# Staging slots of the gate and projection pieces, the place of one spatial weight, and two orders on VectorE in the last step

## What was changed

Gate piece 7 goes to slot 4 instead of 7, the two projection pieces (`ple`) swap slots 3 and 7, and the sample's spatial weight (`wss`) goes to slot 7 instead of 4. It is now loaded after all the other pieces, and the load of the transposed x for tile 5 waits for gate piece 7. The casts of gate pieces 4, 5 and 6 stand one place earlier on their engines, that of `wss` later. In the last step VectorE adds the bias of the spatial gating before it normalises the retention's output, and adds the second half of the residual sum of tile 15 right behind the first.

```diff
--- before.py
+++ after.py
@@ -53,10 +53,10 @@
 for _k in range(8):
     PIECES.append(("out", _k, [6, 8, 9, 3, 5, 6, 4, 8][_k], "AAADADAD"[_k]))
 for _k in range(8):
-    PIECES.append(("gate", _k, [3, 5, 6, 4, 7, 3, 6, 7][_k], "PA"[_k % 2]))
+    PIECES.append(("gate", _k, [3, 5, 6, 4, 7, 3, 6, 4][_k], "PA"[_k % 2]))
 for _k in range(2):
-    PIECES.append(("ple", _k, 3 + 4 * _k, "A"))
-PIECES.append(("wss", 0, 4, "D"))
+    PIECES.append(("ple", _k, 7 - 4 * _k, "A"))
+PIECES.append(("wss", 0, 7, "D"))
 PI = {(_n, _c): _i for _i, (_n, _c, _s, _e) in enumerate(PIECES)}
 IN_LAST = {_s: _i for _i, (_n, _c, _s, _e) in enumerate(PIECES) if _n[:3] == "in_"}
 
@@ -372,7 +372,7 @@
                 elif p == 6:
                     e.wait_ge(sem["xTc"], 2)
                 elif p == 5:
-                    weights(PI["wss", 0])
+                    weights(PI["gate", 7])
                 e.dma_start(out=xst[:], in_=xT_d[T[p].t]).then_inc(sem["xst"], 16)
 
             def load_p(p):
@@ -467,17 +467,16 @@
             for k in range(6, 8):
                 piece(PI["out", k])
             load_p(0)
+            load_p(1)
             e.dma_start(out=gpost[:], in_=gvec_d[:, 0:1024]).then_inc(sem["gpost"], 16)
             for k in range(4):
                 piece(PI["gate", k])
             e.wait_ge(sem["mixa"], 4)
-            piece(PI["gate", 4])
-            piece(PI["wss", 0])
-            for k in range(5, 8):
+            for k in range(4, 8):
                 piece(PI["gate", k])
             for k in range(2):
                 piece(PI["ple", k])
-            load_p(1)
+            piece(PI["wss", 0])
             load_xT(5)
             load_rope(5)
             load_p(2)
@@ -1195,8 +1194,8 @@
             cast("gate", 3)
             sq2(1, PAIR_B)
             rga(4, zb(4, "rg"))
+            cast("gate", 5)
             sq2(2, PAIR_A)
-            cast("gate", 5)
             sga(4, zb(4, "sg"))
             x1Ta(0)
             cast("gate", 7)
@@ -1548,9 +1547,9 @@
             x1(1, PAIR_B)
             gn(4, G[4])
             x1(2, PAIR_A)
-            cast("wss", 0)
             x1(3, PAIR_B)
             ot(4, G[4])
+            cast("wss", 0)
             yg(0, PAIR_Z)
             y(0)
             yg(1, PAIR_A)
@@ -1602,11 +1601,11 @@
             ln(p)
             gn(p, G[4])
             vx(p)
+            bias(p, G[2])
             ot(p, G[4])
             e.wait_ge(sem["rga"], p + 1)
             e.wait_ge(sem["ot"], p + 1)
             e.tensor_tensor(out=c.KRB, in0=c.ot, in1=c.g2, op=ALU.mult).then_inc(sem["mixb"], 1)
-            bias(p, G[2])
             mixa(p, G[2])
 
             def x1_half(i, n, bt, bank):
@@ -1630,9 +1629,9 @@
             x1_half(u, 0, TMP[0][:], G[0])
             x1_half(u, 1, TMP[1][:], G[1])
             xs_half(u, 0, TMP[0][:])
+            xs_half(u, 1, TMP[1][:])
             x1_half(p, 0, BA[0][:, 0:512], Z[0])
             x1_half(p, 1, BA[0][:, 512:1024], Z[1])
-            xs_half(u, 1, TMP[1][:])
             xs_half(p, 0, BA[0][:, 0:512])
             xs_half(p, 1, BA[0][:, 512:1024])
             yg(u, PAIR_C)
@@ -1803,11 +1802,11 @@
             cast("gate", 2)
             rstd2(0)
             pT(0)
+            cast("gate", 4)
             rstd2(1)
-            cast("gate", 4)
+            cast("gate", 6)
             rstd2(2)
             grs(4)
-            cast("gate", 6)
             rstd2(3)
             pT(1)
             q_state(7)
@@ -1815,7 +1814,8 @@
             susg(4)
             pT(2)
             xTc(5)
-            e.wait_ge(sem["castA"], CAST[PI["ple", 1]][1])
+            for i in (PI["ple", 1], PI["wss", 0]):
+                e.wait_ge(sem[CAST[i][0]], CAST[i][1])
             for b in range(7):
                 q_state(b)
             pT(3)
```

## The computation

```python
h = rms_norm(x, norm_pre)
z = h @ w_in                        # 1024 x 3584: su, sv, sg, rq, rk, rv, rg
su, sv = gelu(su), gelu(sv)
v = layer_norm(sv, sgu_ln)          # per position
mixed = einsum('gij,bnjgc->bnigc', tril(w_s), v_chunks) + b_s
a_out = silu(sg) * su * mixed       # spatial gating
q, k = rotary(rq), rotary(rk) * dk ** -0.5
o, s_final = retention(q, k, rv, s0)            # 4 heads, decay per head
o = group_norm(o) * ret_gn
b_out = silu(rg) * o
mix = concat([a_out, b_out]) @ w_out            # 1024 x 1024
x = x + rms_norm(mix, norm_post)                # this sum is x1
x = x + sigmoid(x @ w_ple_gate) * (p @ w_ple_proj)
```

## The kernel as it stood

| what | value |
|---|---|
| median of 3 executions | 413.6 us (413.54 to 414.12) |
| the profiled execution's own time | 414.56 us |
| span of its slowest core (core 4) in the trace | 413.0 us |
| spans of the eight cores | 407.1 to 413.0 us |
| TensorE busy | 386.7 us, 94% of the span |
| VectorE, ScalarE, GpSimd busy | 298.7, 227.7, 213.2 us |
| granted TensorE clock, mean of each core | 0.992 to 1.0 |

### One profiled run, no edit

How to read it: one execution, slowest core, us unless ns; L and a number is a source line. 1 busy time by engine, 2 the same in 40 slices (tenths; PEclk the granted TensorE clock), 3 DMA queues, 4 the chain that set the end, 5 groups by cost and what they waited for, 6 DMA issues and landing times.

```text
span 413.0 us, 8159 instructions; the slowest of 8 cores (407.1 to 413.0 us)
## 1 busy us (share of the span) xinstructions
PE 386.7 (94%) x2268; PEld 188.0 (46%) x2268; DVE 298.7 (72%) x643; ACT 227.7 (55%) x382; POOL 213.2 (52%) x314
## 2 busy tenths in 40 slices
PE   2889899999779999999999999999999999999994
PEld 2534355555334444444454545444444444455441
DVE  1555758958766585858676778778797888878757
ACT  2446559786642774738373555455464737453542
POOL 0444678994383546582828181635445261718420
PEclk9999999999989999999999999999999999999999
DMA  6999989996649956356464656766675664620202
GB/s 184 308 312 292 318 256 298 289 316 159 197 148 166 307 160 161 88 133 157 118 152 129 132 172 239 193 210 182 162 229 146 197 163 100 185 82 23 78 0 103
DMA packets 65659, 74.79 MB, mean 181 GB/s; under 512 B 38096, under 2 KB 45264, under 8 KB 65616
## 3 DMA queue, kind: packets, MB, share of 16 engines
q1 hardware_dynamic: 63312, 72.17, 60.4%
q0 software_dynamic: 2304, 2.10, 3.9%
HBM read 54.20 MB, written 13.63 MB: 164 GB/s over the span
## 4 chain that ended last, share of the span: by engine, by line
PE 53%; DMA 11%; issue 10%; DVE 8%; POOL 7%; ACT 5%; SPq 5%; POOLq 0%; DVEq 0%; ACTq 0%
PE ps_z L618 22%; PE ps_g L732 8%; PE ps_g L751 7%; DMA s_wgate<-w_in 3%; DMA s_ba<-w_in 3%; PE ps_z L588 3%; SPq L351 2%; DMA s_su<-w_gate 2%; PE ps_g L767 2%; DVE s_ba L1434 2%; POOL s_qr L1670 2%; PE ps_t L588 1%; PE ps_g L588 1%; DVE s_stat L1393 1%; DMA s_xt<-s_vx 1%
## 5 line engine op out<-in xcount | busy, mean ns | idle before, releaser
L618 PE MATMUL ps_z<-s_win,s_xt 128*128 128x512 bf16 x672 | 152.5, 379 | 0.0
L618 PEld LDWEIGHTS ps_z<-s_win,s_xt 128*128 128x128 bf16 x672 | 64.1, 98 | 72.5
L732 PE MATMUL ps_g<-s_wout,s_xt 128*128 128x512 bf16 x240 | 55.3, 379 | 1.2 <-DMA s_xt<-s_vx 0.8
L751 PE MATMUL ps_g<-s_wgate,s_xt 128*128 128x512 bf16 x208 | 49.5, 383 | 1.3 <-ACT s_wgate L1017 1.3
L1126 ACT ACTIVATE s_ba<-ps_g 128x1024 f32<-128x1024 f32 x14 | 14.3, 1022 | 53.2 <-PE ps_g L751 53.2
L1693 POOL TENSOR_TENSOR s_stat<-s_stat 128x4 f32<-128x4 f32 x17 | 4.5, 262 | 71.1 <-DVE s_stat L1397 71.1
L732 PEld LDWEIGHTS ps_g<-s_wout,s_xt 128*128 128x128 bf16 x240 | 22.1, 98 | 28.1 <-issue 3.4
L1101 ACT ACT_TABLE_LOAD x27 | 34.6, 1283 | 0.5
L1444 DVE SCALAR_TENSOR_TENSOR s_ba<-s_ba,ps_g 128x1024 f32<-128x1024 f32 x15 | 18.3, 1220 | 19.4 <-ACT s_ba L1126 19.4
L1112 ACT ACTIVATE s_xt<-ps_g 128x1024 bf16<-128x1024 f32 x14 | 14.3, 1022 | 31.1 <-PE ps_g L732 31.1
L751 PEld LDWEIGHTS ps_g<-s_wgate,s_xt 128*128 128x128 bf16 x208 | 19.9, 99 | 24.2 <-issue 3.1
(11 more groups left out here) (235 smaller groups left out, 735.7 us busy)
## 6 DMA issues: line engine op xcount, KB each, us to landing
s_x<-x SPq DMA_DIRECT2D x16, 512.0 KB, 4.7
yp<-s_x SPq DMA_DIRECT2D x14, 512.0 KB, 3.0
s_stage<-w_in SPq DMA_DIRECT2D x13, 512.0 KB, 13.4
s_xst<-xT SPq DMA_DIRECT2D x13, 512.0 KB, 5.5
s_ba<-w_in SPq DMA_DIRECT2D x6, 512.0 KB, 14.1
s_wgate<-w_in SPq DMA_DIRECT2D x6, 512.0 KB, 13.7
s_stage<-st SPq DMA_DIRECT2D x10, 256.0 KB, 4.8
ss_out<-s_stage SPq DMA_DIRECT2D x10, 256.0 KB, 4.5
```

The costliest lines, as they stand in the source:

```text
L618: m = e.matmul(out=Z[n % 2], lhsT=T[p].A[:, k, :], rhs=win[:, k, nb * 512:(nb + 1) * 512], start=(k == 0), stop=(k == 7))
L732: m = e.matmul(out=bank, lhsT=c.A[:, k, :], rhs=wout[:, k, n * 512:(n + 1) * 512], start=(k == 0), stop=(k == 7))
L751: m = e.matmul(out=bank, lhsT=c.A[:, k, :], rhs=wgate[:, k, n * 512:(n + 1) * 512], start=(k == 0), stop=(k == 7))
```

## Measured

About level: a run takes 0.36% less time than it did.

The changed kernel takes 412.7 us against 413.6 us, medians of 20 executions each. The ratio is 0.9964 with a 95% interval of 0.9947 to 0.9981: faster by 1.5 us (0.8 to 2.2). That is outside the forecast range of 407.6 to 411.8.

What follows compares the result with a forecast made beforehand. The prediction took the work around two places, the weight stage's one-slot chain and VectorE's last step, to set the end: 4.4 - 0.5 + 0.9 = 4.8 us, to 408.8, or 409.1 us with a little given back in the loop; range 407.6 to 411.8.

Steps and rivals of the forecast that it cites:

- 4.4 us won in the weight stage: Weight stage: first ple product starts near 111.4 instead of 115.83, 4.4 us earlier, most of it holding to the end.
- 0.5 us given back by VectorE's later cast: Weight stage: VectorE's later wss cast (1.2 us, waiting for its load near 115) holds work up, costing 0.5 us.
- 0.9 us won in the last step: Last step: bias and second sum move into VectorE's idle time; both count, less what the last tanh doesn't follow: 0.9 us.
- the slot chain of the weight stage: Weight stage: gate 4, gate 7 and ple 1 share one slot in a row; after the change no such chain is left.
- both waits of TensorE: Weight stage: TensorE waits 1.29 and 2.32 us for the casts of gate 7 and ple 1; the change removes the chain.
- the sign given for a slower kernel: Weight stage: wss load lands only near 122, VectorE stands before tile 0's first y, about 414.8 us; chance of slower 0.05.
- that most of it would hold to the end: Behind the first ple product: TensorE ran almost without a gap, so most of the 4.4 us should hold to the end.
- the cast's own duration: Weight stage: VectorE's later wss cast was taken to last 1.2 us.
- 0.35 us from the bias: Last step: bias (0.69 us) fills VectorE's 0.98 us idle before the retention's norm, winning some 0.35 us.
- the rest from the second sum: Last step: second sum, 0.68 us, moves from the busy stretch behind 400.50 into the 2.64 us idle before it.

## Looking back

### Why the prediction missed its range

The forecast was 409.1 us, by 4.4 us won in the weight stage, 0.5 us given back by VectorE's later cast, and 0.9 us won in the last step. The time became 412.7 us, faster by 1.5 us (0.8 to 2.2). In means over the eight cores of the profiled executions the terms came out as 2.9, 1.6 given back (the lead at tile 5's output product is 1.3), and 0.9 won in the last step: some 2.1 us of span, not 4.8.

**The main cause.** The gain of the weight stage was lost because VectorE casts the sample's spatial weight ahead of y of tile 0, the finished output of that tile. So that y ended at 118.4 us, no earlier than before the change (117.8), although TensorE was 2.9 us earlier. On three cores the cast waited for its weight, which is now the last piece to load; on the other five it put the addition that ends y beside a product of GpSimd, and the addition took 2.2 us instead of 1.2 to 1.3. What hangs on that y could not move up: it must be stored before the x of tile 5 can be loaded into its buffer, ScalarE takes the square sum of that x ahead of the last tanh and eviction of the stage, and the DMA transpose of tile 4's mix is issued behind that load. ScalarE waited 7.2 to 11.1 us there, against at most 2.7 before. With that one cast moved behind the y and nothing else changed, y ended at 115.8, the lead at tile 5's output product was 3.6 us instead of 1.3, and the kernel took 409.4 us, ratio 0.9865 (0.9804 to 0.9927) to the kernel before, against 0.9964 for the change. With the store of tile 0 left out, so that the x could be loaded at once, it took 409.8 us.

**Right: the slot chain of the weight stage.** The prediction said that the last gate piece, given a slot that frees earlier, would be cast by about 106, and that TensorE's first product with the projection weight (`ple`) would start near 111.4 instead of 115.8. On the slowest core the cast ended at 105.8, the product started at 110.8, and both waits of TensorE, 1.29 and 2.32 us, are gone. The spatial weight's load landed near 115 as said, at 114.9 on that core, and not near 122, the sign given for a slower kernel.

**Too large: the size of that gain.** The 4.4 us were read on core 4, the slowest before, which reached that product last, at 115.8; the others reached it at 111.0 to 115.1. They are also more than the two waits named, which make 3.6: a third of 0.86 us, for ScalarE's copy of the transposed x1, went with them. Over the eight cores the first `ple` product moved from 113.4 to 110.5, by 2.9 us. The slowest core was not the same in the two executions (4 before, 7 after), so the mean is the better estimate of a stage's gain.

**Wrong: that most of it would hold to the end.** This is the step that failed. The prediction took TensorE's nearly gapless work behind the first `ple` product as a sign that the stage shifts as a whole, and charged VectorE's later cast with 0.5 us; 1.6 us were lost. It looked only at what the cast holds up on TensorE (the gate product of tile 2, which did start earlier, at 116.8 in the mean against 120.1) and not at what else waits for the y behind it. The lead of 2.9 us was 2.3 us at tile 4's output product and 1.3 us at tile 5's, and 1.3 us was left at tile 15's, where such a mean differs by some 1 us between executions.

**What made the x later still.** The load of x was issued 2.3 us later than before, and took 7.5 us until the square sum instead of 5.1. Before, it was issued within 1.1 us of the first of GpSimd's seven state loads; in the changed kernel it comes 1.6 to 6.7 us after that one; with those loads moved away it took 4.2 us. The same seven loads then cost more elsewhere, 416.6 us in all: issuing them holds GpSimd for about 3.8 us (2.19 and 1.62, and 2.24 and 1.62 in the new place), there ahead of small steps that the next norm waits for. Letting ScalarE do its other work before the square sum brought nothing either (413.2 us): the eviction of v waits for the same sum, and tile 4's output product for the DMA transpose behind the load of x.

**Right on five cores of eight: the cast's own duration.** It was priced at 1.2 us. It took 1.22 us on five cores, 1.59 and 1.80 us on two, and 2.34 us on core 7, where GpSimd's product of u and gate, 1.26 us, started with it. The Trainium skill, SBUF — State Buffer, section "SBUF: two separate sides", says that a VectorE instruction with two inputs in SBUF and a GpSimd instruction that reads SBUF exclude each other for the whole instruction. The trace agrees: on core 0 the same cast started 0.24 us before GpSimd's product of norm and gate, took 1.22 us, and that product took 2.12 us instead of 1.26.

**Right: the last step.** The prediction had 0.35 us from the bias and the rest from the second sum, 0.9 us in all. From tile 15's output product to the end the mean fell from 24.6 to 23.7 us, and with these two orders alone it was 23.8. How the 0.9 us divide between the two was not measured.

**Open.** The store of tile 0's y took 2.8 us in the mean, from its issue to that of the load behind it, before the change, and 4.5 us after. The state loads are not all of it: with them moved away the mean was still 3.5 us, and on two cores 4.7 us. Nor is the change: with the orders of the last step alone, the weight stage being that of before, it was 2.7 to 2.9 us on six cores and 5.2 and 5.8 us on the other two. The transfers of core 0 show where it sits. The second row is GB/s in 40 slices of 0.15 us; the first kernel is the one with the state loads later, from 117 us, and its load of x was issued at 121.8:

```profile
DMA  0000009999999962004000001000000000000066
GB/s 0 0 0 0 0 0 382 410 410 382 437 382 382 410 246 55 27 0 109 0 0 0 0 0 27 0 0 0 0 0 0 0 0 0 0 0 0 0 109 137
```

The kernel before, same core, from 116 us, with its load issued at 119.2:

```profile
DMA  0000000009999999960040000000197768969999
GB/s 0 0 0 0 0 0 0 0 0 382 382 437 382 437 382 410 437 246 0 0 109 0 0 0 0 0 0 0 55 246 246 246 246 273 410 273 410 410 376 280
```

The bytes have moved in 1.3 us in both, up to 119.4 and 118.6; behind them 2.4 us pass in one and 0.6 us in the other until the load is issued. The Trainium skill, DMA: Bandwidth & Descriptors, section "Anatomy of one DMA — SWDGE (gpsimd) path", puts most of a transfer's fixed time, some 2 us, into the confirmation that the last byte has landed, and calls HBM the heaviest target; it says so of transfers that GpSimd issues, while this store is SyncE's. The wait sits at that place, but its length varied here from 0.6 to 2.4 us for one and the same store, and what makes it longer was not found.

### What to carry to other kernels

When a stage gets faster, follow each buffer through it, not only the engine that sets the pace: here a result, its store, and the next load into its buffer formed a path of 9.3 us on the slowest core before the change, with 4.7 us to spare behind it, and with one cast put ahead of the result, 1.6 of the 2.9 us that the removed waits had won were gone at the next output products. An instruction that may wait for the last transfer of a queue belongs behind what does not need it and has others waiting. And size a stage's gain by the mean of the cores, not by the waits of the one that was slowest in one execution.

### What was not expected of the hardware

- A 512 KB store moved in 1.3 us, and the load that waits for it was issued 0.6 us later in one kernel and 2.4 us later in another, on the same core number, with nearly no other transfer of that core in flight.
- One 512 KB load took 4.2 us to its use with GpSimd's state loads (128 KB each on the page, cast to bfloat16 on the way) moved away, and 7.5 us with them in flight.
- TensorE's output product of tile 4 took 5.30 us instead of 3.62 on core 7 of the changed kernel, behind a wait of 2.38 us, with the same 16 matmuls. The busy times by stretch (us: stretch, length, busy of each engine, granted clock, DMA share, GB/s) show why:

```profile
137.20:139.00 1.80, 1.72 (x5) 0.68 (x6) 1.70 (x2) 1.55 (x2) 1.17 (x3) 0.64 0.94 250
139.00:141.00 2.00, 2.00 (x6) 0.76 (x5) 1.07 (x2) 1.99 (x7) 1.27 (x1) 0.50 0.52 85
141.00:143.00 2.00, 2.00 (x16) 1.13 (x15) 0.28 (x3) 1.86 (x7) 0.62 (x2) 0.98 0.91 284
```

  In finer stretches the granted clock was still 1.00 from 137.0 to 137.5, when the product started, 0.50, the lower level of 1.2 GHz, from 138.0 to 141.0, and 1.00 again from 141.5, before the product ended. So the product lost 1.68 us on top of the wait of 2.38 us; in the kernel before it ran at 1.00. Core 6 of the changed kernel waited 1.85 us at the same place, and its product took 3.61 us.
